# Pooling sums by VectorE in f32 from a channel-major projection, pooling branch merged second

## The edit

- xc is made right after the u stage, channel-major, by `w_stationary` from four single ring units in the chunk order 7, 6, ... 0. ACT copies each block in f32 into `R` (viewed as 8 rows of 16 + 1040 columns, `xc(c, ...)`), once the residual of the step before is stored.
- DVE makes the trailing sums in f32: for window w, log2(w) additions of a row and its shifted copy (`zbuf` and the new `win` in turn), in the first pass a correction of the first w columns (`early`), then sum - w * xc, written as bf16 into used parts of `R` (`pooled`). 1/w moves into `wpT`. For window 2 it is one subtraction. Chunks 7 to 3 stand ahead of merge 0 on DVE, chunks 2, 1 and 0 between its first items (`POOL_LATE`).
- `pool_tile` and its matmuls with `bands` are gone; for samples 16 small matmuls with the state remain (`pool_samples`).
- The order is xc, merge 0, merge 2, convolution, merge 1. The fold lies in the xc stage (first half, behind chunks 1 and 0) and in merge 0 (second half, items 12 to 19), and ACT makes all its copies.
- The new state's rows of both branches are transposed together in merge 1 (item 4) and leave by one row of `stage`.
- SP loads the residual in every step during the convolution, after merge 2's last matmul.

The core of the diff:

```diff
@@ tensor: the xc stage @@
+            for n, c in enumerate(POOL_ORDER):
+                for w in range(nw):
+                    ev = [("used", ("wxc", k, c // 2))] if c % 2 == 0 and w == nw - 1 else []
+                    w_stationary(("xc", k, c, w), ("wxc", k, c // 2), c % 2, from_T, k, w, "pe_xc", *ev)
+                if p == 0 and n >= 6:
+                    for m in range(4 * (n - 6), 4 * (n - 5)):
+                        fold(k, 0, m)
+            if has_samples(k):
+                pool_samples(k)
             merge(k, 0)
+            merge(k, 2)
...
             merge(k, 1)
-            for t in range(nt + 1):
...
-                    x_stationary(("xcp", k, order[t]), [("wxc", k, h) for h in range(2)], T, order[t], "pe_xc", *ev)
...
-                    pool_tile(k, order[t - 1])
-            merge(k, 2)
@@ scalar @@
+            if k > 0:
+                for i in range(n_tiles(k - 1)):
+                    q.wait_ge(*at("stored", k - 1, i))
...
+                    engine.activation(out=xc(c, t0, t0 + nn), in_=bank(key, 0, nn), func=AF.Copy).then_inc(
+                        *up("act_xc", ("taken", key), ("xc in R", k, c, w)))
@@ vector @@
+            if j < levels:
+                shift = 1 << j
+                lo = HALO - (width - 2 * shift)
+                src = Rf[:, a:a + PCOLS] if j == 0 else zwin if j % 2 == 1 else win
+                dst = zwin if j % 2 == 0 else win
+                if j > 0:
+                    q.wait_ge(*at("window", k, c, j - 1))
+                engine.tensor_tensor(out=dst[:, lo:HALO + PT], in0=src[:, lo:HALO + PT],
+                                     in1=src[:, lo - shift:HALO + PT - shift], op=ALU.add).then_inc(
+                    *up("dve_pool", ("window", k, c, j)))
...
+            pool_halo(k)
+            for c in POOL_ORDER[0:5]:
+                pool_chunk(k, c)
+                if p == 0 and c == 6:
+                    pool_weights(k)
+            if has_samples(k):
+                pool_samples(k)
             merge(k, 0)
+            merge(k, 2)
@@ sync @@
+            q.wait_ge(*at("branch done", k, 2))
+            for c in range(8):
+                q.wait_ge(*at("paced", k, c))
...
+                load_R(k, c)
```

More of the change, by code:

```diff
@@ L644, in merge @@
             for t in range(len(items) + 2):
-                if t < len(items) and (br < 2 or t > 0):
+                if br == 0 and STEPS[k][1] == 0 and 12 <= t < 20:
+                    fold(k, 1, t - 12)
+                if br == 1 and t == 4:
+                    q.wait_ge(*at("conv rows", k))
+                    transpose_rows(("cro", k), zsf[:, :, :].rearrange("p c t -> p (c t)"))
+                    if next_layer(k):
+                        conv_state(next_layer(k))
+                if t < len(items):
                     gate(k, br, t)
@@ L926, in merge @@
             for t, (jp, jj, w) in enumerate(merge_items(k)):
+                if br == 0 and STEPS[k][1] == 0 and 12 <= t < 20:
+                    fold(k, 1, t - 12)
+                if br == 1 and t == 4:
+                    row = ("cro", k)
+                    q.wait_ge(*at("transposed", row))
+                    to_stage(row, ps[0:ROW_XC + 2 * SP_, C.place(row) * 512:C.place(row) * 512 + 1024],
+                             ROW_XC + 2 * SP_).then_inc(*up("act_rows", ("rows", row), ("taken", row)))
                 n = blocks(k)[w][1]
@@ L1079, in _ @@
-            merge(k, 2)
+            if p == 0:
+                q.wait_ge(*at("wpp", l, 1))
             for i in range(7):
@@ new lines, in pool_weights, with pool_halo @@
+                                     op1=ALU.mult).then_inc(*up("dve_wpT", *ev))
+        def pool_halo(k):
+            p = STEPS[k][1]
+            halo = Rf[:, 0:8 * PCOLS].rearrange("p (c t) -> p c t", c=8)[:, :, 0:HALO]
+            if k > 0:
+                for i in range(n_tiles(k - 1)):
+                    q.wait_ge(*at("stored", k - 1, i))
+            if p == 0:
+                engine.memset(halo, 0.0).then_inc(*up("dve_pool", ("halo", k)))
+            else:
+                engine.tensor_copy(out=halo, in_=zsf[:, :, ROW_XC:ROW_XC + HALO]).then_inc(*up("dve_pool", ("halo", k)))
@@ new lines, in pool_chunk, with pool_samples @@
+        def pool_chunk(k, c):
+            for j in range(c // 2 + 2 if c >= 2 else 1):
+                pool_step(k, c, j)
+        def pool_samples(k):
+            key = ("pool", k)
+            q.wait_ge(*at(*key))
+            for c in range(8):
+                q.wait_ge(*at("xc in R", k, c, 2))
+                engine.scalar_tensor_tensor(out=pooled(c, PT, SP_),
+                                            in0=xc(c, PT, NTOK),
+                                            scalar=float(1 - POOL_W[c // 2]), in1=bank(key, c * SP_, SP_),
+                                            op0=ALU.mult, op1=ALU.add).then_inc(
+                    *up("dve_pool", *([("taken", key), ("samples pooled", k)] if c == 7 else [])))
@@ L1452, in _ @@
                         *up("dve_spatial", ("taken", ukey), *([("branch", k, 0, w)] if c == 7 else [])))
-            if p == 0:
-                pool_weights(k)
+            pool_halo(k)
[3 more added lines that the diff above has]
+                    pool_weights(k)
+            if has_samples(k):
+                pool_samples(k)
             merge(k, 0)
-            if p == 0:
-                for m in range(1, 8, 2):
-                    fold(k, 0, m)
-            m = 0
+            merge(k, 2)
             for c in range(8):
```

329 lines of the change are left out of this document (138 added, 191 removed).

## The computation

```python
proj = x @ w_in                       # (B, T, 9216): u | v | bg | cg | xb | xc | three gates
ha = u * (tril(W_s) LN(v) + b)        # branch A, chunks of 128 positions
hb = bg * conv3(cg * xb)              # branch B
# branch C, pool_mixer(xc, ...), window w of channel group g, p = xc:
mean = (sum of the last w rows of p) / min(pos + 1, w)
y = einsum('btgc,gcd->btgd', mean - p, w_pool) * pool_scale
# merge
merged = sig(g0) * (ha @ w_proj_a) + sig(g1) * (hb @ w_proj_b) + sig(g2) * (hc @ w_proj_c)
h = LN(ALPHA * x + merged @ w_o);  out = LN(ALPHA * h + relu(h @ w_ff1)**2 @ w_ff2)
```

## Where the time went without the edit

| | |
|---|---|
| time, median of 3 runs (2486.05 to 2486.52) | 2486.06 us |
| span of the profiled execution, slowest core | 2485.2 us |
| spans of the 8 cores | 2482.3 to 2485.2 us |
| PE busy | 2450.5 us, 99% |
| DVE busy | 1197.4 us, 48% |
| ACT busy | 763.1 us, 31% |
| POOL busy | 275.9 us, 11% |
| DMA engines, mean | 98 GB/s |

### One profiled run, no edit

One profiled execution on the slowest core, in us unless ns is written; L12 is line 12 of the kernel. 1 busy time (PEld: TensorE's weight loads), 2 busy tenths in 40 slices (PEclk: granted clock), 3 DMA queues, 4 the chain that ended last, 5 costly groups with the idle time before them and its releaser, 6 DMA issues.

```text
span 2485.2 us, 39325 instructions; the slowest of 8 cores (2482.3 to 2485.2 us)
## 1 busy us (share of the span) xinstructions
PE 2450.5 (99%) x14364; PEld 1312.6 (53%) x14364; DVE 1197.4 (48%) x2103; ACT 763.1 (31%) x1410; POOL 275.9 (11%) x337
## 2 busy tenths in 40 slices
PE   6999999999999999999999999999999999999998
PEld 2666665555444444444456666655554444544443
DVE  3546327444844532733573662373447354146335
ACT  2123235222512222611341333272235122325132
POOL 3011101100011101010010110111001111100000
PEclk9999999999999999999999999999999999999999
DMA  9789536785986635567595883648759675365561
GB/s 143 100 136 173 85 49 82 108 115 80 196 120 77 79 68 76 78 94 95 94 181 86 135 112 61 86 62 108 94 80 185 79 85 68 66 89 69 68 85 68
DMA packets 309968, 243.18 MB, mean 98 GB/s; under 512 B 9058, under 2 KB 292962, under 8 KB 309748
## 3 DMA queue, kind: packets, MB, share of 16 engines
q0 software_dynamic: 288864, 190.26, 58.5%
q1 hardware_dynamic: 20916, 50.41, 6.6%
HBM read 398.75 MB, written 23.60 MB: 170 GB/s over the span
## 4 chain that ended last, share of the span: by engine, by line
PE 96%; DMA 1%; ACT 1%; DVE 1%; issue 1%; POOL 0%; DVEq 0%; ACTq 0%; POOLq 0%
PE ps L524 93%; DMA T<-xT 1%; PE ps L534 1%; PE ps L701 1%; PE ps L558 1%; PE ps L627 1%; PE ps L551 0%; ACT T L873 0%; POOL T L421 0%; DVE R L1393 0%; POOL ring L422 0%; ACT xctm L952 0%; DVE fb L1436 0%; DVE stat L1190 0%; DVE stage L1382 0%
## 5 line engine op out<-in xcount | busy, mean ns | idle before, releaser
L524 PE MATMUL ps<-T,ring 128*128 128x384 bf16 (+2 forms) x7040 | 1285.8, 338 | 4.0 <-DVE B L1450 1.5
L524 PEld LDWEIGHTS ps<-T,ring 128*128 128x128 bf16 x7040 | 682.8, 98 | 534.5 <-issue 7.1
L524 PE MATMUL ps<-ring,B 128*128 128x512 bf16 x2560 | 561.7, 379 | 0.6 <-issue 0.4
L524 PEld LDWEIGHTS ps<-ring,B 128*128 128x128 bf16 x2560 | 248.2, 98 | 295.6 <-issue 6.0
L524 PE MATMUL ps<-B,ring 128*128 128x384 bf16 (+2 forms) x1920 | 370.3, 338 | 0.0
L1404 DVE TENSOR_TENSOR B<-fa,ps 128x512 bf16<-128x512 f32 (+2 forms) x320 | 185.8, 584 | 245.3 <-ACT fa L973 245.0
L973 ACT ACTIVATE fa<-ps 128x512 f32<-128x512 f32 (+2 forms) x320 | 162.9, 513 | 426.5 <-PE ps L524 424.9
L1259 DVE TENSOR_TENSOR fb<-fa,ps 128x384 f32<-128x384 f32 (+1 forms) x160 | 93.5, 584 | 373.5 <-PE ps L524 373.2
L931 ACT ACTIVATE fa<-ps 128x384 f32<-128x384 f32 (+2 forms) x240 | 122.8, 514 | 478.4 <-PE ps L524 356.9
L524 PEld LDWEIGHTS ps<-B,ring 128*128 128x128 bf16 x1920 | 187.9, 98 | 147.2
L524 PE MATMUL ps<-ring,T 128*128 128x512 bf16 x976 | 219.6, 382 | 4.7 <-DMA T<-xT 4.7
(11 more groups left out here) (124 smaller groups left out, 1316.2 us busy)
## 6 DMA issues: line engine op xcount, KB each, us to landing
ring<-w_in POOLq DMA_DIRECT2D x112, 512.0 KB, 10.4
ring<-w_ff POOLq DMA_DIRECT2D x64, 512.0 KB, 14.4
ring<-w_ff POOLq DMA_DIRECT2D x32, 1024.0 KB, 11.5
ring<-w_in POOLq DMA_DIRECT2D x14, 1024.0 KB, 10.3
ring<-w_proj_a POOLq DMA_DIRECT2D x16, 512.0 KB, 16.6
R<-x_p SPq DMA_DIRECT2D x16, 512.0 KB, 7.7
ring<-w_proj_b POOLq DMA_DIRECT2D x16, 512.0 KB, 10.6
ring<-w_pp POOLq DMA_DIRECT2D x16, 512.0 KB, 6.4
```

The costliest lines, as they stand in the source:

```text
L524: ins = engine.matmul(out, a, b, start=m == 0, stop=m == n - 1)
```

## Expected

PE's own work, busy 2450.5 of 2485.2 us, was taken as the bound. Savings of 6.8 us in steps 0 and 2 and 5.2 in 1 and 3, together 24.0, gave 2486.06 - 24.0 = 2462.1 us; range 2459.5 to 2472.5.

## Timing with the edit

New time over old: 0.9901, so faster.

The changed kernel takes 2461.97 us at the median of four runs (2461.70 to 2462.54), beside 2486.06 for the kernel before (2485.48 to 2486.52): a ratio of 0.9901, interval 0.9890 to 0.9913, or 24.1 us less.

A forecast was written before the change was run, and what follows sets the result against it.

The forecast's parts named there:

- Terms 1 and 2: On PE: removed pooling matmuls save 6.98 us in steps 0/2, 5.2 in 1/3; the xc projection's new form saves 0.5 with samples.
- Term 3: On PE in steps 0 and 2: 16 added sample matmuls with the pooled state cost 0.65 us, at dearest 1.3.
- What must stay hidden: DVE's pooling ahead of merge 0 makes PE wait nowhere; slack 3.7 us in steps 0/2, 11 us in steps 1/3.
- rival (b): DVE's shifted same-tensor additions far dearer than any row; 1.88 us each eats the gain, double price gives 2537 us; chance 0.04.
- (a): Weight-load issues hold DVE up in steps 0 and 2, PE waits 5.1 us in each: up to 2472.3 us; chance 0.12.
- Rival (c): Store and reload of `w_pp` for merge 2 over 13 us late; 10 us late gives 2482; chance 0.04 including the unseen.
- The residual and the order of the merges: Residual loads moved into the convolution and moved merges: no cost in PE's own time, no wait.

## Looking back

### Why the prediction held, and where it did not

The forecast was 2462.1 us, and 2461.97 was measured, in the range of 2459.5 to 2472.5.

**Terms 1 and 2 held.** The xc stage, the fold and the samples on PE were counted at 32.4 us in step 0 and took 32.08. The 0.65 us of a pooled tile stands in the row of the run with the matmuls back and comes out of its span, and its 16-column half out of the 6 us for 240 matmuls. The method behind it, distances of starts instead of written durations, is what made the size right: the removed pooling matmuls' modelled durations would have promised nearly five times as much.

**Term 3 was mis-sized.** I took 0.65 us for the 16 sample matmuls, the rate of a pooled tile, and they took 126.53 - 126.13 = 0.40. Half of a tile's matmuls have 128 columns; all of these have 16, at 25 ns each, as in the run without 240 of them. It is 0.25 us in two steps, 0.5 in all.

**The step "What must stay hidden" failed in its mechanism,** though not in its verdict. It said that PE isn't stopped until it needs the bank of projection 0, after 11 blocks, with a slack of 3.7 us. The bank that stops PE first is that of the samples, which was taken before all of them and is wanted by projection 2, 139.71 - 135.26 = 4.45 us earlier. The prediction listed the pooled samples as work on DVE and didn't follow their bank. By its own count of DVE that bank would have been late: 135.26 is S + 40.8, and DVE was to reach merge 0 at S + 41.9. What saved the time is a second error in the other direction. DVE was there at S + 37.5, 4.4 us earlier: the gap between two long dependent operations is 0.10 us, not 0.17; the two small copies ahead of a chunk take 0.16 from 98.75 to 98.91, not 0.35; the last operation of a chunk takes 1.23, not 1.28; the eight sample operations take 0.65 until the next start, where the count left 41.9 - 4.2 - 35.4 = 2.3. (Its seven gaps for 1.0 us are an error too: at 0.17 they are 1.2.) True slack 3.2, forecast slack 3.7: near each other by luck. The runs with five more additions show which bank it is, since the same lateness costs 12 us with the samples early and 1.5 with them late.

**The price of a wait was mis-sized.** Each rival counted a late DVE at the length of PE's wait. The runs with a wait of 3.5 us or more cost more than that: 12 for 7.2, 27 for 21.7, 64 for 50, and in the single run with the copies 15 for 9.4. The break-even of rival (b), x = 0.64 us more per addition, or 13.4 us per step, still comes out about right, by luck: ten more additions are 13.3 us per step, and that kernel is level with the one before (1.0009, 0.9997 to 1.0021). The prediction's slacks give 23.8 us of waits for it; there were 21.7, and some 5 us more that were no wait.

**Rivals (a) and (b) did not happen here.** (a) needed ten operations stretched by load issues. While DVE works from 98.75 to 131.96 POOL issues seven loads, some of them beside additions, but the 72 additions of the run lie between 1216 and 1239 ns and the copies at 164 to 176. (b) needed additions of 1.88 us or more; a shifted view of the same tensor costs nothing visible. Both would bite if they did, as the added operations show.

**Rival (c)** erred on the safe side: the last fold stood at S + 77.8, the load was issued at S + 84.2, where a landing of the store at S + 94 was counted. Its argument against (c), that the landing varies by 0.2 us, does not hold: within the changed kernel alone the four stores take 4.4 to 15.3 us. The ones of the second half, which matter here, were quick. At 15.3 us the store would have landed at S + 94.5, about as counted. What the prediction left out is that POOL, whose queue is in order, stands for 18.0 us in each of the two steps behind that store. The loads behind it came in time.

**The residual and the order of the merges,** costed at nothing, were worth nothing: the first by a run of its own, the second only by what is left over in the run with the matmuls back, which has to cover everything else too. The merges' order was not tried by itself.

### What to carry to other kernels

Where PE has no idle time, price a removed matmul by the distance between starts in its own stage, and the change in time follows. Where work moves to another engine, list for every PSUM bank that this engine releases who takes it next, small side products first: here products of 16 columns had less than half the slack of the large ones (3.2 against 7.2 us), and moving it behind them made the kernel far less sensitive (1.5 us lost instead of 12 for the same lateness). Don't price a stall of PE at its length alone, but look at the granted clock behind it.

### What the hardware did that I had not expected

In a kernel that keeps PE at 99%, the waits of 3.5 to 9 us for DVE that were read here go with a stretch at half the clock: 0.83 over the 10 us that hold the end of a wait of 3.47 us, 0.53 over the 11 us that hold the end of one of 8.4, 0.50 from 144 to 150 us behind one of 5.27. The waits of 1.6 us for `wpT` do not: core 1 of the run with ten more additions and the samples late shows 1.00 in the 10 us from 110 to 120, in which one lies, and in the 10 behind it:

```profile
110.00:120.00 10.00, 8.41 (x59) 5.57 (x58) 9.37 (x18) 3.65 (x8) 0.00 (x0) 1.00 0.42 55
120.00:130.00 10.00, 10.00 (x63) 5.91 (x62) 8.96 (x11) 7.27 (x14) 0.87 (x1) 1.00 0.09 10
...
144.00:150.00 6.00, 5.59 (x18) 2.70 (x19) 5.90 (x22) 1.38 (x3) 0.00 (x0) 0.50 1.14 112
```

The Trainium skill, "TensorE: Matmul & The Clock Gate", section "What's actually happening", has two states of the clock gate, 1.2 and 2.4 GHz. The trace agrees: the granted clock of 0.50 is the lower one, and eight matmuls behind the wait are written with 2.72 us that have 1.46 at full clock.

The other surprise is the store of `w_pp`: 12.7 us to land in the kernel before, and 4.7 for each of the repeated stores. The traffic beside it differs. The first window below is that of the 12.7 us in the kernel before. The other two are those of two stores in the changed kernel, of the second half (it lands within 5 us) and of the first half (15.3 us):

```profile
211.40:224.10 12.70, 12.70 (x87) 8.33 (x86) 8.85 (x27) 5.02 (x10) 2.62 (x3) 1.00 1.23 237
...
173.60:178.60 5.00, 5.00 (x38) 3.43 (x36) 0.99 (x2) 0.89 (x2) 0.00 (x0) 1.00 0.61 210
127.20:142.50 15.30, 15.30 (x103) 9.94 (x102) 12.78 (x33) 4.42 (x8) 3.50 (x4) 1.00 1.03 174
```

The DMA engines are busier beside the slow stores (share 1.23 and 1.03) than beside the quick one (0.61). That this makes the difference wasn't tried.
